# Decoder block on one core: weight chunks and the last stage's matrices loaded ahead, across the joints of three programs

**Trace summary.** The page is one execution under the profiler, slowest core; times in us unless marked ns, Lnnn a source line. Parts: engine busy times, 40 slices in busy tenths (PEclk is TensorE's granted clock), DMA queues, the critical chain, the costliest instruction groups (busy, mean ns, idle before and its releaser), DMA issues. The chain is left out here.

```text
span 2644.9 us, 38932 instructions
## 1 busy us (share of the span) xinstructions
PE 2448.1 (93%) x12202; PEld 1975.2 (75%) x12203; DVE 1685.6 (64%) x2611; ACT 1373.4 (52%) x1843; POOL 290.5 (11%) x359
## 2 busy tenths in 40 slices
PE   6899999998974999999999999999999999999498
PEld 5566677776863777878887878789788997987266
DVE  6466553344355787766777776876667667667186
ACT  3344444444213666655656655665556555556242
POOL 1111111000141000000000000000000000000144
PEclk9899999998976999999999999999999999999699
DMA  4054424315736999876969876966869666669453
GB/s 124 9 181 144 143 97 144 136 42 188 183 66 236 320 368 348 300 259 217 345 232 353 302 262 216 363 239 218 314 212 325 219 218 247 214 218 337 164 207 128
DMA packets 329641, 584.35 MB, mean 221 GB/s; under 512 B 17528, under 2 KB 106104, under 8 KB 329504
## 3 DMA queue, kind: packets, MB, share of 16 engines
q1 hardware_dynamic: 304000, 502.33, 54.6%
q0 software_dynamic: 16192, 47.11, 5.7%
q10 hardware_dynamic: 9376, 33.95, 3.8%
HBM read 496.79 MB, written 86.56 MB: 221 GB/s over the span
## 5 line engine op out<-in xcount | busy, mean ns | idle before, releaser
L1566 DVE TENSOR_TENSOR e_lo<-e_raw,e_hi 128x2048 fp32r<-128x2048 f32 x346 | 790.5, 2286 | 180.4 <-ACT e_hi L1388 180.2
L1388 ACT ACTIVATE e_hi<-e_raw 128x2048 fp32r<-128x2048 f32 x346 | 658.8, 1912 | 182.2 <-PE e_prod L1326 90.9
L1286 PE MATMUL e_prod<-e_xT,e_hi 128*128 128x448 f32 x1456 | 486.0, 385 | 1.8 <-ACT e_y L1415 1.7
L1288 PE MATMUL e_prod<-e_xT,e_lo 128*128 128x224 f32 x1664 | 410.5, 267 | 0.0
L1264 PE MATMUL e_prod<-e_hi,e_xT 128*128 128x512 f32 x1216 | 398.3, 399 | 3.0 <-issue 3.0
L1288 PEld LDWEIGHTS e_prod<-e_xT,e_lo 128*128 128x128 f32 x1664 | 326.3, 196 | 6.1 <-issue 2.1
L1286 PEld LDWEIGHTS e_prod<-e_xT,e_hi 128*128 128x128 f32 x1456 | 283.3, 195 | 21.6 <-ACT e_y L1415 5.0
L1264 PEld LDWEIGHTS e_prod<-e_hi,e_xT 128*128 128x128 f32 x1216 | 231.4, 190 | 55.3 <-issue 2.2
L1264 PE MATMUL e_prod<-e_lo,e_xT 128*128 128x512 f32 x608 | 242.7, 399 | 0.0
L1326 PE MATMUL e_prod<-e_hi,e_act_hi 128*128 128x512 f32 x568 | 229.6, 404 | 0.0
L1326 PE MATMUL e_prod<-e_hi,e_act_lo 128*128 128x512 f32 x568 | 224.0, 394 | 0.0
(11 more groups left out here) (334 smaller groups left out, 3854.4 us busy)
## 6 DMA issues: line engine op xcount, KB each, us to landing
e_raw<-in_w_e_dram SPq DMA_DIRECT2D x384, 1024.0 KB, 9.8
scratch_y<-m_zeros SPq DMA_DIRECT2D x23, 2048.0 KB, 10.5
scratch_y<-e_y ACTq DMA_DIRECT2D x32, 512.0 KB, 8.2
m_w_raw<-in_w_in_dram SPq DMA_DIRECT2D x24, 512.0 KB, 4.4
scratch_y<-e_y ACTq DMA_DIRECT2D x13, 384.0 KB, 9.6
m_prob<-in_x_dram SPq DMA_DIRECT2D x8, 512.0 KB, 4.0
m_w_raw<-in_w_out_dram SPq DMA_DIRECT2D x8, 512.0 KB, 4.5
m_kT<-in_x_dram SPq DMA_DIRECT2D x8, 512.0 KB, 5.7
```

What stands on the lines that cost most here:

```text
L1286: nc.tensor.matmul(out[:, :, 0:BR], w_hi[:, k, cols], xT[:, kk, :, :], start=kk == 0, stop=False)
L1288: ins = nc.tensor.matmul(out[:, 1, 0:BR], w_lo[:, k, cols], xT[:, kk, 0, :], start=False, stop=False)
L1388: nc.scalar.activation(hi[c % (AHEAD + 1)][:, :, :], raw[c % RAW][:, :, :], ACT.Copy).then_inc(s("hi"), 1)
L1566: nc.vector.tensor_tensor(lo[slot][:, :, :], raw[c % RAW][:, :, :], hi[slot][:, :, :].bitcast(F32), ALU.subtract).then_inc(s("lo"), 1)
```

**Old kernel.**

| what | value |
|---|---|
| device time, median of 3 (lowest, highest) | 2648.87 us (2646.36, 2652.43) |
| the profiled execution: its own time, its span | 2646.54 us, 2644.9 us |
| TensorE matmul busy | 2448.1 us, 93% |
| VectorE busy | 1685.6 us, 64% |
| ScalarE busy | 1373.4 us, 52% |
| expert weight loads (L1221) | 384 of 1 MB, 9.8 us each from issue to landing (median) |
| mean traffic over the span | 221 GB/s |

**Computes.**

```python
# moe: logits = xn @ w_router + b_router; the four best experts of each token
def expert_block(xb, e):
    h = xb @ w1[e] + b1[e]                     # w1[e] 1024 x 2048
    glu = minimum(h[..., ::2], 7.0)
    lin = clip(h[..., 1::2], -7.0, 7.0)
    act = glu * sigmoid(1.702 * glu) * (lin + 1.0)
    return act @ w2[e] + b2[e]                 # w2[e] 1024 x 1024
h = h + sum_over_four(gate * expert_row)
# last stage
gate = sigmoid(rms_norm(h, g_ple) @ w_ple_gate)   # 1024 x 1024
h = h + gate * (p @ w_ple_proj)                   # 256 x 1024
return rms_norm(h, g_final)
```

**Patch.** The six chunk buffers become global. In the mixer, `prob`, `probT`, `v` and one `negc` lie in them, and at its end SyncE reads the first expert from the table and loads chunks 0 to 3. In the experts' program each iteration then loads chunks 4 to 11 of its own pass and 0 to 3 of the next; after the last pass these four are loaded too. The first splits come ahead of the bias work, and the row numbers of `y` after them. The loops test a register (`passes - p`), and the short body stands ahead of the long one. At the end SyncE loads `p`, `w_ple_proj` and `w_ple_gate` into the buffers, and the finish uses them there.

```diff
+EARLY = 4
+def load_chunk(sp, dram, e, to, c):
+    kh, w, g1, g2 = KD // 2, D // 2, 4, 2
...
+    return sp.dma_start(to[:, :, :], of[0].rearrange("e (k p) n -> p e k n", p=P)
+                        [:, ds(e, 1), half * kh:(half + 1) * kh, n * w:(n + 1) * w].rearrange("p e k n -> p (e k) n"))
@@ phase_mixer, SyncE
             sp.wait_ge(s("cleared"), 16 * 23)
+            sp.wait_ge(s("o"), NG)
+            sp.wait_ge(s("table"), 1)
+            e = sp.value_load(g["table"][0:1, 0:1], min_val=0, max_val=E_ - 1)
+            for c in range(EARLY):
+                load_chunk(sp, dram, e, g["raw"][c], c).then_inc(s("first_chunks"), 16)
@@ phase_experts, SyncE
+            sp.wait_ge(sem("m_first_chunks"), 16 * EARLY)
+            for c in range(EARLY):
+                sp.sem_inc(s(f"w{c}"), 16)
+            passes = total(sp)
             with sp.Fori(0, NPASS - 1) as p:
-                with sp.If(rows_left(sp, p) > 0):
-                    e = expert(sp, p)
-                    for c in range(C):
-                        split_done(sp, p - (c < RAW), (c - RAW) % C)
+                with sp.If(passes - p > 0):
+                    e, e_next = expert(sp, p), expert(sp, p + 1)
+                    for c in range(EARLY, C + EARLY):
+                        ahead, c = divmod(c, C)
+                        split_done(sp, p + ahead - (c < RAW), (c - RAW) % C)
...
+                        load_chunk(sp, dram, e_next if ahead else e, raw[c % RAW], c).then_inc(s(f"w{c}"), 16)
+            sp.wait_ge(s("done"), C * passes + C)
+            for c in range(EARLY):
+                sp.wait_ge(s(f"w{c}"), 16 * passes + 16)
+            load_ahead(sp, dram, raw, sem)
+            settle(sp, s)
@@ phase_experts, TensorE (the other engines' loops are tested in the same way)
-                with pe.If(rows > 0):
-                    with pe.If(rows > P):
-                        body_two()
+                with pe.If(passes - p > 0):
+                    with pe.If(rows_left(pe, p) <= P):
+                        body_one()
                     with pe.Else():
-                        body_one()
+                        body_two()
@@ phase_experts, ScalarE
+            high(0, 0)
+            high(0, 1)
             act.wait_ge(s("b1_whole"), 1)
...
+            high(0, 2)
+            high(0, 3)
             act.wait_ge(s("b1_turned"), 1)
...
-            for c in range(2):
-                high(0, c)
             for b in range(PB):
                 high_x(0, b)
-            for c in range(2, AHEAD + 1):
-                high(0, c)
@@ new, called at the end of the experts' program
+def load_ahead(sp, dram, raw, sem):
+    def two(of, k):
+        return dram[of][0, k * P:(k + 2) * P, :].rearrange("(k p) n -> p k n", p=P)
+    flat = [chunk[:, :, :].rearrange("p k w -> p (k w)") for chunk in raw]
+    sp.dma_start(flat[0].rearrange("p (a c) -> p a c", c=PLE), dram["p"][0, 0].rearrange("(a p) c -> p a c", p=P)
+                 ).then_inc(sem("z_p"), 16)
+    sp.dma_start(flat[1].rearrange("p (k n) -> p k n", n=D), two("w_ple_proj", 0)).then_inc(sem("z_p"), 16)
+    for a in range(KD // 2):
+        sp.dma_start(flat[2 + a].rearrange("p (k n) -> p k n", n=D), two("w_ple_gate", 2 * a)).then_inc(sem("z_w"), 16)
@@ phase_finish
+        shared = [chunk[:, :, :].rearrange("p k w -> p (k w)")[:, a * D:(a + 1) * D] for chunk in g["raw"] for a in range(2)]
+        raw = shared[4:]
+        part = raw
+        h = [sb(f"h{t}", [P, D]) for t in range(NT // 2)] + shared[0:4]
...
-                act.wait_ge(s(f"w{k % RAW}"), 16 * (k // RAW) + 16)
+                act.wait_ge(s("w"), 64)
```

More of the change, by code:

```diff
@@ L67, in settle @@
     eng.sem_inc(sem("settled"), 1)
+EARLY = 4
+def load_chunk(sp, dram, e, to, c):
+    kh, w, g1, g2 = KD // 2, D // 2, 4, 2
+    if c < 2 * g1:
+        of, half, n = dram["w_e1"], c % 2, c // 2
+    else:
+        of, half, n = dram["w_e2"], (c - 2 * g1) // g2, (c - 2 * g1) % g2
+    return sp.dma_start(to[:, :, :], of[0].rearrange("e (k p) n -> p e k n", p=P)
+                        [:, ds(e, 1), half * kh:(half + 1) * kh, n * w:(n + 1) * w].rearrange("p e k n -> p (e k) n"))
 def phase_mixer(nc, dram, g, sem):
@@ L116, in phase_mixer @@
         kT = [sb(f"kT{j}", [P, T]) for j in range(2)]
-        v = [sb(f"v{j}", [P, NT, P]) for j in range(2)]
-        prob = [[sb(f"prob{b}{m}", [P, T]) for m in range(2)] for b in range(2)]
-        probT = [[sb(f"probT{b}{m}", [P, NT, P]) for m in range(2)] for b in range(2)]
+        shared = [chunk[:, :, :].rearrange("p k w -> p (k w)")[:, m * T:(m + 1) * T] for chunk in g["raw"] for m in range(2)]
+        prob = [[shared[2 * b + m] for m in range(2)] for b in range(2)]
+        probT = [[shared[4 + 2 * b + m].rearrange("p (a t) -> p a t", t=P) for m in range(2)] for b in range(2)]
+        v = [shared[8 + j].rearrange("p (a t) -> p a t", t=P) for j in range(2)]
         stat = sb("stat", [P, 4, 2, 5])
@@ L124, in phase_mixer @@
         mix = [sb(f"mix{j}", [P, T]) for j in range(2)]
-        negc = [[sb(f"negc0{m}", [P, T]) for m in range(2)], [sin, cos]]
+        negc = [shared[10:12], [sin, cos]]
         zeros = sb("zeros", [P, D // 4])
@@ L1130, in _ @@
             own.step(nc.vector.tensor_copy(g["table"][:, 0:3 * NPASS], proj[0:1, 0:3 * NPASS]))
-            own.step(nc.vector.tensor_copy(g["table"][:, 3 * NPASS:], pass_end[0:1, E_ - 1:E_]))
+            nc.vector.tensor_copy(g["table"][:, 3 * NPASS:], pass_end[0:1, E_ - 1:E_]).then_inc(s("table"), 1)
 def phase_experts(nc, dram, g, sem, free):
@@ L1155, in phase_experts @@
         LAST = BR - P
-        raw = [sb(f"raw{c}", [P, KH, W]) for c in range(RAW)]
+        raw = g["raw"]
         hi = [sb(f"hi{n}", [P, KH, W], F32R) for n in range(AHEAD + 1)]
@@ L1189, in first_row, with total @@
             return eng.value_load(table[0:1, ds(p + NPASS, 1)], min_val=0, max_val=E_ * T)
+        def total(eng):
+            return eng.value_load(table[0:1, 3 * NPASS:3 * NPASS + 1], min_val=1, max_val=NPASS)
         def rows_left(eng, p):
@@ L1206, in _ @@
                              ).then_inc(s("b1"), 16)
-            w1 = dram["w_e1"][0].rearrange("e (k p) n -> p e k n", p=P)
-            w2 = dram["w_e2"][0].rearrange("e (k p) n -> p e k n", p=P)
+            sp.wait_ge(sem("m_first_chunks"), 16 * EARLY)
+            for c in range(EARLY):
+                sp.sem_inc(s(f"w{c}"), 16)
+            passes = total(sp)
             with sp.Fori(0, NPASS - 1) as p:
-                with sp.If(rows_left(sp, p) > 0):
-                    e = expert(sp, p)
-                    for c in range(C):
-                        split_done(sp, p - (c < RAW), (c - RAW) % C)
-                        if (c - RAW) % C >= C - G2:
[L1216 to L1223, removed]
+                with sp.If(passes - p > 0):
[3 more added lines that the diff above has]
+                        split_done(sp, p + ahead - (c < RAW), (c - RAW) % C)
+                        if (c - RAW) % C >= C - G2:
+                            done(sp, p + ahead - 1, c - RAW + C)
+                        load_chunk(sp, dram, e_next if ahead else e, raw[c % RAW], c).then_inc(s(f"w{c}"), 16)
[4 more added lines that the diff above has]
+            settle(sp, s)
         @block.tensor
@@ L1339, in _ @@
                 turn(0, b)
+            passes = total(pe)
             with pe.Fori(0, NPASS - 1) as p:
-                rows = rows_left(pe, p)
                 def body_one():
@@ L1371, in body_two @@
                     pe.sem_inc(s("act_turned"), G1)
-                with pe.If(rows > 0):
-                    with pe.If(rows > P):
+                with pe.If(passes - p > 0):
+                    with pe.If(rows_left(pe, p) <= P):
+                        body_one()
+                    with pe.Else():
                         body_two()
-                    with pe.Else():
-                        body_one()
         @block.scalar
@@ L1403, in _ @@
             act.sem_inc(s("y_free"), G2)
-            for c in range(2):
-                high(0, c)
             for b in range(PB):
                 high_x(0, b)
-            for c in range(2, AHEAD + 1):
-                high(0, c)
+            passes = total(act)
             with act.Fori(0, NPASS - 1) as p:
-                rows = rows_left(act, p)
                 def y_out(blocks, c):
@@ L1501, in tail @@
                         act.sem_inc(s("y_out"), 16)
-                with act.If(rows > 0):
+                with act.If(passes - p > 0):
+                    rows = rows_left(act, p)
                     rows_next = rows_left(act, p + 1)
-                    for big in (True, False):
+                    for big in (False, True):
                         with (act.If(rows > P) if big else act.If(rows <= P)):
@@ L1513, in _ @@
                                     tail(1 + big, last)
-            n = act.value_load(table[0:1, 3 * NPASS:3 * NPASS + 1], min_val=1, max_val=NPASS)
-            act.wait_ge(s("y_out"), 32 * n + 32)
```

(64 more changed lines are left out.)

**Predicted.** The prediction took the expert loop as full, TensorE hardly resting, so gains lay at the two joints around it: 9 + 13 + 5 = 27 us, from 2648.9 to 2622 us, range 2602 to 2641.

**Outcome.** The kernel now needs 0.88% less time.

The changed kernel takes 2624.9 us (median of 4 runs, 2624.15 to 2626.09) against 2649.36 us for the kernel before: ratio 0.9912, 95% interval 0.9896 to 0.9927. The forecast was 2622 us, range 2602 to 2641.

What follows compares the result with a forecast made beforehand.

Steps and rivals of the forecast that it cites:

- its two large terms: 9 us at the joint before the experts' loop and 13 us at the joint between loop and finish, from loads issued ahead.
- both stops of TensorE at the first pass: Two 3 to 6 us stops without visible releaser at the first joint, which may stay; no gain counted for them.
- The skipped iterations: At the loop's end, skipped iterations compare a register rather than load a number: 5 us of the 23 us wait.
- The matrices loaded ahead: At the second joint, the 6 MB loaded ahead land inside ScalarE's wait between the programs: 13 of 20 us gained.
- The chunks loaded ahead: At the first joint, four loads issued during VectorE's barrier wait, splits before bias work, gather meeting fewer loads: 9 us gained.
- The rival that was named: At both joints, transfers in flight delay what barriers wait for, giving back slightly more than saved: 2655 us; slower given 0.04.

**Why the time was right and most of the reasons were not.**

The forecast of 2622 us, from a gain of 27 us, was met: 2624.9 us, 24.5 us less than before. It was met by luck, since its two large terms were wrong and the largest cause was not among them. The first joint below is the stretch between the mixer and the experts' loop, the second the one between the loop and the finish.

**The main cause: the order of the two bodies.** With the short body put ahead of the long one, and nothing else, the kernel before falls from 2644.9 to 2624.6 us (ratio 0.9919). With the long body put first again, the changed kernel rises from 2619.3 to 2635.9 us. The prediction gave this no term. It saw both stops of TensorE at the first pass, 6 and 3 us with no visible releaser, and said that they may stay; they are about 9 us of what the order takes away. The short body serves passes of up to 128 rows, 19 of the 32. Where the long body stands first, it lies between the branch and these short passes; 9 of them follow a long pass, and those nine take 365.7 to 371.7 us in sum in the three kernels with the long body first (the kernel before, the same with register tests, the changed kernel with its order put back), against 358.5 to 362.0 in the seven with the short one first, while TensorE stands 6.0 to 7.0 us ahead of the first pass against 0.7 at most. What the runs show is that the order makes the stops; how it does is less sure.

For the stops at the first pass the trace points to late instructions. TensorE stands from 828.9 to 834.9 us in the kernel before. The DMA view of that stop, from 831.5 to 833.5 us, has a packet of 16 KB on an instruction queue, and there is one in the second stop too, 838.3 to 841.2 us:

```profile
q8 instruction: 1, 0.02, 3.6%
```

```profile
q8 instruction: 1, 0.02, 2.6%
```

In all three kernels with the long body first TensorE comes out of its first stop 1.8 to 2.0 us after such a packet has ended. With the order alone changed none moves on q8 from 812 to 826 us, and TensorE starts at 819.8 without a stop. The Trainium skill, "Runtime: NRT & Kernel Launch", section "Instruction fetch mechanics", says that a taken branch whose target is outside the pages held forces a fetch by DMA before execution goes on. The trace agrees in that the stops stand ahead of the far body, have such a packet in them, and vanish when the body is near; no run here changed the fetch alone, so this stays a reading. It does not explain the loop: from 1150 to 2450 us no packet moves on an instruction queue in either order, and yet the nine passes are slower. At one of them ScalarE's stop ahead of the body was 4.17 us in place of 3.61, again with no releaser; what makes the nine 4 to 13 us longer in sum stays open.

**The skipped iterations: right in kind, too small.** The prediction took 5 us for comparing a register in place of loading a number in the iterations that skip their body. The wait between the last store of `y` and the finish falls from 23.3 to 11.8 us, and goes back to 23.5 when the changed kernel loads the numbers again: 11.4 us over 18 skipped iterations, 0.6 us each. In the measured time they are worth 9 us alone on the kernel before, 5.5 us beside the new order, and nothing measurable in the changed kernel (ratio 0.9909 without them, 0.9906 and 0.9912 with them). There the 6 MB are on their way during that wait, and the shorter wait makes the finish 5.7 us longer; the other 6 us should remain, but the runs do not show them.

**The matrices loaded ahead: 13 us predicted, about 5 found.** This is the largest step of the sum that failed. It read the chain of work that ended last, which waited 19.88 us for a slice of the gate matrix, and took it that without this wait the finish would start sooner; it also took the gate matrix's start 22 us after the barrier for a wait, of which the row has 2.98 us. But a second path was as long. TensorE's projections (`p` times `w_ple_proj`, with `b_e2`) come first and run back to back at about 4 us a tile for all eight tiles, and the gate matmuls follow at once. The first projection and the first gate matmul, before and then after:

```profile
2503.38 5.21 PE L1855 MATMUL z_bank<-z_h,z_sig 128*128 128x512 f32 x8 [1.44 <-DMA z_h<-in_w_ple_proj_dram]
...
2536.29 0.80 PE L1883 MATMUL z_bank<-z_gate_hi,z_hT_hi 128*128 128x512 f32 x1
```

```profile
2484.41 6.35 PE L1876 MATMUL z_bank<-raw,z_sig 128*128 128x512 f32 x8 [11.47 <-ACT z_g_final L1980]
...
2517.92 0.80 PE L1904 MATMUL z_bank<-z_gate_hi,z_hT_hi 128*128 128x512 f32 x1
```

The finish's program begins at 2484.0 us before and 2465.2 after. So the projections start 19.3 us after the barrier in both, and the gate matmuls 52.3 and 52.8 us after it. Before, the projections waited for `p` and `w_ple_proj`; now they wait for `b_e2`, which stands behind the 6 MB. The DMA view of the second joint, before and then after:

```profile
z_hn<-in_b_e_dram SPq DMA_DIRECT2D x3, 128.0 KB, 2.6
```

```profile
z_hn<-in_b_e_dram SPq DMA_DIRECT2D x3, 128.0 KB, 13.1
```

The Trainium skill, "DMA: Bandwidth & Descriptors", section "Queues, rings and completion order", says that on each DMA engine descriptors are consumed in ring order, and the trace agrees: 2.6 us to landing with nothing ahead, 13.1 behind 6 MB of the same queue. What the loads ahead are worth shows where they are taken out or moved:

- with none of the three loaded ahead, the projections start 23.4 us after the barrier and the finish takes 163.9 us, against 158.6 and 159.2 in the changed kernel;
- with the numbers loaded again in the skipped iterations, so that the 6 MB have 11.7 us more, they start 13.0 us after the barrier and the finish takes 152.9 us;
- with the gate matrix moved behind `b_e2`, this lands in 2.5 us and the projections start at 9.7 us, but then TensorE stands 7.87 us for VectorE's sums, and the finish takes 158.8 us. On one chip that kernel took 2611.8 us and the one with none ahead 2618.0.

**The chunks loaded ahead: 9 us predicted, a loss of 3 to 7 found.** From the writing of the routing table to VectorE's first read of a product, the five kernels with the chunks ahead and the short body first take 48.1 to 51.7 us, and the kernel before with the new order 44.3 us, with the register tests too 44.7. The two stops that the order removed hid this loss: from before to after the joint got 3.2 us shorter in sum. ScalarE's first instruction before is the rounded copy of the experts' bias `b_e1`; after, two chunk splits stand ahead of it. Its rows, before and then after:

```profile
814.82 1.91 ACT L1396 ACTIVATE e_b<-e_y 64x2048 fp32r<-64x2048 f32 x1 [35.11 <-DVE e_y L1540]
```

```profile
815.18 3.71 ACT L1413 ACTIVATE e_hi<-raw 128x2048 fp32r<-128x2048 f32 x2 [38.59 <-SPq L1233]
820.04 1.92 ACT L1423 ACTIVATE e_b<-e_y 64x2048 fp32r<-64x2048 f32 x1 [1.15 <-DVE e_y L1564]
```

The first split waits for SyncE, which waits for all four chunks, and starts 10.2 us after the barrier (805.0). The bias copy then comes 15.0 us after the barrier in place of 7.5, and behind it the first copy of the turned rows of x 21.4 us after it in place of 15.5. The bias load itself stands behind the chunks on the same queue and would have come late too. The DMA view of before, then of after:

```profile
e_y<-in_b_e_dram SPq DMA_DIRECT2D x2, 256.0 KB, 3.7
```

```profile
e_y<-in_b_e_dram SPq DMA_DIRECT2D x2, 256.0 KB, 12.7
```

Since the change moves the chunks and the order of the splits together, which of the two costs how much stays open.

**The rival that was named**, transfers in flight that hold up whatever the barriers wait for, was near the truth: what was held up were the first loads and splits behind the barriers. By the lengths of the two joints and the finish it cost about what these loads gained, and not more.

So the sum, 9 + 13 + 5 = 27 us, met the measured 24.5 us by two terms too large, one too small and one missing. The chunks and the three matrices loaded ahead, together, are worth nothing that the runs can show: 0.9906 and 0.9912 with it, 0.9898 (0.9883 to 0.9913) with the new order and tests alone. By those lengths the loads ahead lose 6 to 7 us at the first joint against that kernel and gain 2 to 3 in the finish. In the two profiled executions 3.0 of the 20.5 us between the spans lie in the mixer, whose work is not reordered, and that stage varied by 9 us over all runs; they are put down to no cause. The order alone has 13 us in the stretches behind the routing table (10.6 in the first joint, 5.0 in the loop, less 2.7 behind it) and 20.3 in the medians, so some 7 us of it are not located.

**What to carry to other kernels.**

In this kernel the order of two branch bodies was worth 17 to 20 us and the test of the skipped iterations up to 9. So treat both as costs of their own in a loop with run-time bounds: put the body that runs first, or most often, next to its branch, and test a register rather than load a number in iterations that do nothing. When large loads are moved ahead of a barrier, look at what the next program issues first on the same queue: a small load that is needed at once now stands behind them, and ask whether another path is as long as the wait that goes. And when a diff moves loads and touches control flow too, give each its own term, and time the control flow alone first.

**What the runs showed of the hardware.**

TensorE's stop ahead of the first pass was 6.0 to 7.0 us in the three kernels with the long body first, with a 16 KB packet of an instruction queue in each, and 0 to 0.7 us in the seven with the short one first. An iteration that only loads a number and skips its body costs 0.6 us more than one that compares a register. And the four chunks issued into the first joint had not landed 20 us later: in the windows of after, the DMA share is high while little is moved, beside the last scatters of row lists, which took 14.7 us to land (13.3 us in the kernel with nothing loaded ahead).

```profile
792.00:796.00 4.00, 0.00 (x0) 0.00 (x0) 0.00 (x0) 0.00 (x0) 0.00 (x0) 0.50 0.77 70
796.00:800.00 4.00, 0.00 (x0) 0.00 (x0) 0.00 (x0) 0.00 (x0) 0.00 (x0) 0.50 0.87 34
800.00:804.00 4.00, 0.00 (x0) 0.00 (x0) 0.00 (x0) 0.00 (x0) 0.00 (x0) 0.50 0.86 101
804.00:808.00 4.00, 0.00 (x0) 0.00 (x0) 2.70 (x3) 0.00 (x0) 1.15 (x2) 0.50 1.05 405
```

At the second joint of the same kernel the queue moved 422 GB/s in such a wait:

```profile
2459.00:2462.00 3.00, 0.00 (x0) 0.00 (x0) 0.00 (x0) 0.00 (x0) 0.00 (x0) 0.50 1.03 422
```

What slows the first joint's loads to 34 to 101 GB/s was not tried.
